# Levels of the chunk's decayed attention: order of operands, neighbours in the diagonal's product, narrower stationary operands

**Profile.** How to read it: one execution, slowest core, us unless ns; L and a number is a source line. 1 busy time by engine, 2 the same in 40 slices (tenths; PEclk the granted TensorE clock), 3 DMA queues, 4 the chain that set the end, 5 groups by cost and what they waited for, 6 DMA issues and landing times.

```text
span 392.6 us, 6547 instructions; the slowest of 8 cores (390.5 to 392.6 us)
## 1 busy us (share of the span) xinstructions
PE 380.8 (97%) x2692; PEld 361.7 (92%) x2692; DVE 242.2 (62%) x403; ACT 203.5 (52%) x269; POOL 83.6 (21%) x52
## 2 busy tenths in 40 slices
PE   8999999999999999999999999999989999999993
PEld 8677999999999999999999999998878898899992
DVE  5779729877477867397657488483648640076333
ACT  4796654399742596913796712977454211220041
POOL 0000030702522002802004500186624300000000
PEclk9999999999999999999999999999999999999997
DMA  7995333223343352060353235795675055599601
GB/s 197 308 318 200 107 123 107 72 76 136 109 124 105 107 164 93 27 214 15 109 174 109 67 109 165 213 272 195 172 230 160 3 135 190 133 317 336 237 2 57
DMA packets 21246, 58.77 MB, mean 150 GB/s; under 512 B 2304, under 2 KB 7424, under 8 KB 21216
## 3 DMA queue, kind: packets, MB, share of 16 engines
q1 hardware_dynamic: 21216, 58.35, 47.0%
HBM read 56.70 MB, written 1.64 MB: 149 GB/s over the span
## 4 chain that ended last, share of the span: by engine, by line
PE 86%; ACT 5%; DMA 3%; DVE 3%; issue 1%; SPq 1%; DVEq 0%; ACTq 0%
PE ps L523 28%; PE ps L495 16%; PE ps L497 16%; PE ps L496 16%; PE ps L789 4%; DMA xraw<-in_x_prefix 3%; PE ps L722 2%; DVE ti L1382 1%; ACT sq L896 1%; ACT xa L877 1%; PE ps L571 1%; PE ps L812 1%; PE ps L565 0%; PE ps L813 0%; PE ps L597 0%
## 5 line engine op out<-in xcount | busy, mean ns | idle before, releaser
L495 PE MATMUL ps<-xa,whi 128*128 128x344 f32 x288 | 94.2, 327 | 1.5 <-DVE xa L1213 1.5
L497 PE MATMUL ps<-xa,wlo 128*128 128x344 f32 x288 | 92.1, 320 | 0.0
L496 PE MATMUL ps<-xa,whi 128*128 128x344 f32 x288 | 91.9, 319 | 0.0
L523 PE MATMUL ps<-xn,raw 128*128 128x136 f32 x640 | 78.0, 279 | 0.0
L523 PEld LDWEIGHTS ps<-xn,raw 128*128 128x128 f32 x640 | 76.8, 190 | 0.5 <-issue 0.4
L495 PEld LDWEIGHTS ps<-xa,whi 128*128 128x128 f32 x288 | 54.1, 188 | 4.3 <-DVE xa L1213 1.9
L496 PEld LDWEIGHTS ps<-xa,whi 128*128 128x128 f32 x288 | 54.1, 188 | 0.0
L497 PEld LDWEIGHTS ps<-xa,wlo 128*128 128x128 f32 x288 | 54.1, 188 | 0.0
L446 POOL TENSOR_TENSOR wlo<-raw,whi 128x1024 fp32r<-128x1024 f32 x10 | 25.3, 2531 | 63.5 <-ACT whi L885 63.5
L1347 DVE SCALAR_TENSOR_TENSOR xc<-xbuf,vec,xc 128x1024 f32<-128x1024 f32 (+1 forms) x48 | 34.8, 795 | 0.0
L450 POOL TENSOR_TENSOR glo<-graw,ghi 128x256 fp32r<-128x256 f32 x8 | 8.9, 1109 | 101.6 <-ACT ghi L965 101.6
(11 more groups left out here) (225 smaller groups left out, 705.1 us busy)
## 6 DMA issues: line engine op xcount, KB each, us to landing
raw<-in_w_tiles SPq DMA_DIRECT2D x72, 512.0 KB, 5.2
lraw<-in_w_tiles SPq DMA_DIRECT2D x16, 512.0 KB, 11.6
xraw<-in_x_prefix SPq DMA_DIRECT2D x4, 896.0 KB, 14.9
rowraw<-in_x_rows SPq DMA_DIRECT2D x14, 256.0 KB, 4.2
graw<-in_w_gates SPq DMA_DIRECT2D x8, 128.0 KB, 3.4
xraw<-in_x_own SPq DMA_DIRECT2D x1, 544.0 KB, 6.0
xf<-in_x_own SPq DMA_DIRECT2D x1, 544.0 KB, 6.4
out_y<-xf SPq DMA_DIRECT2D x2, 272.0 KB, 2.7
```

The source lines that it names most:

```text
L495: pe.matmul(dst, wh, mh, start=first, stop=False)
L496: pe.matmul(dst, wh, ml, start=False, stop=False)
L497: return pe.matmul(dst, wl, mh, start=False, stop=last)
L523: ins = pe.matmul(ps[:, bank, c0:c0 + OWN], w[:, k, :], operand[:, k, :], start=k == 0, stop=k == KT - 1)
```

**Starting point.**

| what | value |
|---|---|
| time, median of 3 runs (lowest to highest) | 394.61 us (394.32 to 395.44) |
| the profiled execution's own time | 394.38 us |
| its span, from the first to the last instruction, slowest core | 392.6 us |
| PE busy (matmul) | 380.8 us, 97% |
| PEld busy (weight loads, overlap PE) | 361.7 us, 92% |
| DVE, ACT, POOL busy | 62%, 52%, 21% |
| granted TensorE clock, 8 cores | 0.995 to 0.998 |
| chain that ended last | PE 86%, ACT 5%, DMA 3%, DVE 3% |

**Reference program.**

```python
g = log_sigmoid(a_lo @ w_a2 + b_a) / GATE_NORM            # per token, head and key dim
b = cumsum(g)                                             # within the chunk
att[t, s] = sum_d q[t, d] * k[s, d] * exp(b[t, d] - b[s, d])   # s <= t
o = att @ v + (q * exp(b)) @ S
S_new = exp(b_last) * S + (k * exp(b_last - b)).T @ v
```

**Modification.**

- Neighbours (m = 1): q of each odd token is multiplied by the decay from its even neighbour and stands beside q itself in a new tile `qlate`. Level 0's product has these 64 columns as well (192 in place of 128; for samples 12 in place of 8), and `keep_level(0)` copies the neighbours from the same product. The m = 1 level is gone, so there are 6 further levels and none after `ya(1)`.
- Order: ScalarE's exponentials and VectorE's operands of the first two levels stand ahead of both engines' stores of M's first half.
- Levels of 64, 32 and 16: each pair of blocks has a matmul of its own, with only the m early tokens as stationary operand and the m late ones as moving operand, in place of one matmul per head with all 128 tokens stationary.

```diff
-        qown = take("qown", [P, HEADS, OWN], F32)
+        qlate = take("qlate", [P, HEADS, 64 + OWN + SLEN // 2], F32)
+        qown = qlate[:, :, 64:64 + OWN]
...
-        LV = len(LEVELS)
+        LV = len(LEVELS) - 1
...
                 if l == 0:
                     pe.wait_ge(s["bown_ok"], HEADS)
                     pe.wait_ge(s["q_ok"], 2)
+                    pe.wait_ge(s["near_ok"], 1)
                     for h in range(HEADS):
-                        pe.matmul(ps[:, 2, h * P:(h + 1) * P], kown[:, h, 0:CHUNK], qown[:, h, 0:CHUNK], start=True, stop=True)
+                        pe.matmul(ps[:, 2 + h // 2, h % 2 * 192:(h % 2 + 1) * 192], kown[:, h, 0:CHUNK], qlate[:, h, 0:64 + CHUNK], start=True, stop=True)
                     for h in range(HEADS):
-                        ins = pe.matmul(ps[quad(h), 3, 256:256 + SLEN], kown[:, h, CHUNK:OWN], qown[:, h, CHUNK:OWN], start=True, stop=True)
+                        ins = pe.matmul(ps[quad(h), 3, 384:384 + 3 * SLEN // 2], kown[:, h, CHUNK:OWN], qlate[:, h, 64 + CHUNK:], start=True, stop=True)
...
                 for h in range(HEADS):
-                    late = src[:, h, 0:CHUNK].rearrange("p (n w m) -> p n w m", w=2, m=m)[:, :, 1, :]
-                    ins = pe.matmul(ps[:, b, h * 64:(h + 1) * 64], src[:, h, 0:CHUNK], late, start=True, stop=True)
+                    if m >= 16:
+                        for n in range(64 // m):
+                            e = 2 * m * n
+                            ins = pe.matmul(ps[e:e + m, b, h * 64 + m * n:h * 64 + m * (n + 1)], src[:, h, e:e + m], src[:, h, e + m:e + 2 * m],
+                                            start=True, stop=True)
+                    else:
+                        late = src[:, h, 0:CHUNK].rearrange("p (n w m) -> p n w m", w=2, m=m)[:, :, 1, :]
+                        ins = pe.matmul(ps[:, b, h * 64:(h + 1) * 64], src[:, h, 0:CHUNK], late, start=True, stop=True)
...
             ya(0)
             ya(1)
-            level(LV)
             for h in range(3):
                 state(h)
...
             rows_hi(7)
+            act.wait_ge(s["near_d"], 1)
+            act.activation(qlate[:, :, 0:64], qlate[:, :, 0:64], ACT.Exp, scale=1.0 / GATE_NORM)
+            act.activation(qlate[:, :, 64 + OWN:], qlate[:, :, 64 + OWN:], ACT.Exp, scale=1.0 / GATE_NORM).then_inc(s["near_e"], 1)
+            level_exp(0)
+            level_exp(1)
             m_store(0)
             m_store(2)
             rows_hi(8)
-            level_exp(0)
             rows_hi(9)
-            level_exp(1)
             level_exp(2)
...
-            level_exp(LV - 1)
             m_store(4)
...
                 if l == 0:
                     dve.wait_ge(s["att_zero"], 1)
-                    dve.copy_predicated(att[:, :, :], ident[:, :].bitcast(U32).rearrange("p (o n) -> p o n", o=1).to_broadcast([P, HEADS, P]),
-                                        ps[:, 2, :].rearrange("p (h n) -> p h n", h=HEADS))
+                    own2, late2 = (ps[:, 2:4, 0:384].rearrange("p b (h n) -> p b h n", h=2)[:, :, :, c] for c in (slice(64, 192), slice(0, 64)))
+                    att4 = att[:, :, :].rearrange("p (b h) n -> p b h n", b=2)
+                    for g in range(2):
+                        dve.copy_predicated(att4[:, g], ident[:, :].bitcast(U32).rearrange("p (o n) -> p o n", o=1).to_broadcast([P, 2, P]), own2[:, g])
                     dve.wait_ge(s["mask_in"], 16)
-                    dve.copy_predicated(atts[:, 0, :], lmask[:, LV, 0:SLEN], ps[:, 3, 256:256 + SLEN]).then_inc(s["lev_kept"], 1)
+                    ins = dve.copy_predicated(atts[:, 0, :], lmask[:, LV + 1, 0:SLEN], ps[:, 3, 384:384 + SLEN])
+                    ins.then_inc(s["near_kept"], 1)
+                    dve.wait_ge(s["near_kept"], 1)
+                    for g in range(2):
+                        dve.copy_predicated(att4[:, g, :, 1:P:2], lmask[:, LV, :].rearrange("p (o n) -> p o n", o=1).to_broadcast([P, 2, 64]), late2[:, g])
+                    dve.copy_predicated(atts[:, 0, 1:SLEN:2], lmask[:, LV + 1, SLEN + SLEN:SLEN + SLEN + SLEN // 2],
+                                        ps[:, 3, 384 + SLEN:384 + SLEN + SLEN // 2]).then_inc(s["lev_kept"], 1)
                     return
...
             dve.memset(att[:, :, :], 0.0).then_inc(s["att_zero"], 1)
+            near = ((qlate[:, :, 0:64], 0, CHUNK), (qlate[:, :, 64 + OWN:], CHUNK, OWN))
+            for dst, c0, c1 in near:
+                ins = dve.tensor_tensor(dst, bown[:, :, c0 + 1:c1:2], bown[:, :, c0:c1:2], ALU.subtract)
+            ins.then_inc(s["near_d"], 1)
             distance(0)
             distance(1)
+            dve.wait_ge(s["near_e"], 1)
+            for dst, c0, c1 in near:
+                ins = dve.tensor_tensor(dst, dst, qown[:, :, c0 + 1:c1:2], ALU.mult)
+            ins.then_inc(s["near_ok"], 1)
+            level_operands(0)
+            level_operands(1)
             m_store(1)
             m_store(3)
-            level_operands(0)
             keep_level(0)
             distance(2)
-            level_operands(1)
...
+            keep_level(LV)
             dve.wait_ge(s["lev_qk"], LV)
...
             out_a(0)
             out_a(1)
-            keep_level(LV)
             dve.wait_ge(s["lev_kept"], LV + 1)
```

More of the change, by code:

```diff
@@ L297, in build @@
             "kt_hi", "kt_lo", "row_hi", "row_lo", "m_part", "m_done", "m_act", "m_dve", "st_ok",
-            "lev_d", "lev_e", "lev_qk", "lev_done", "lev_kept", "att_zero", "qb_d", "qb_e", "qb_ok", "kt_d", "kt_e", "kt_ok", "dlast_ok",
+            "lev_d", "lev_e", "lev_qk", "lev_done", "lev_kept", "near_d", "near_e", "near_ok", "near_kept", "att_zero", "qb_d", "qb_e", "qb_ok", "kt_d", "kt_e", "kt_ok", "dlast_ok",
             "v_ok", "vtr_done", "attd_ok", "vv_ok", "so_done", "so_ok", "ktr_done", "ktT_ok", "o_done", "kv_done", "kv_ok", "kvs_done", "kvs_ok", "st0_in",
@@ L770, in _ @@
                 m_item(j)
+            assert PT - 1 == LV
             def ya(i, between=None):
@@ L1479, in keep_level @@
                     c0 = SLEN + SLEVELS.index(m) * SLEN // 2
-                    ins = kept(atts[:, :, :], lmask[:, LV, c0:c0 + SLEN // 2], ps[:, b, 256:256 + SLEN // 2])
+                    ins = kept(atts[:, :, :], lmask[:, LV + 1, c0:c0 + SLEN // 2], ps[:, b, 256:256 + SLEN // 2])
                 ins.then_inc(s["lev_kept"], 1)
@@ L1515, in _ @@
             dve.wait_ge(s["kt_e"], 1)
-            dve.wait_ge(s["lev_done"], LV)
+            dve.wait_ge(s["lev_done"], LV + 1)
             dve.tensor_tensor(qk[0][:, :, :], kown[:, :, :], dist[0][:, :, :], ALU.mult).then_inc(s["kt_ok"], 1)
@@ L1526, in _ @@
             out_a(1)
-            keep_level(LV)
             dve.wait_ge(s["lev_kept"], LV + 1)
-            dve.copy_predicated(attd[:, :, 0:SLEN], lmask[:, LV, 20:20 + HEADS * SLEN].rearrange("p (h n) -> p h n", h=HEADS),
+            dve.copy_predicated(attd[:, :, 0:SLEN], lmask[:, LV + 1, 20:20 + HEADS * SLEN].rearrange("p (h n) -> p h n", h=HEADS),
                                 atts[:, :, :].to_broadcast([P, HEADS, SLEN])).then_inc(s["attd_ok"], 1)
```

**Predicted.** The prediction took TensorE, busy for 97% of the span, to bound the kernel. Its terms, -1.0 - 1.0 + 0.35 - 0.7, summed to -2.35 us, and it forecast 392.3 us, range 391.2 to 393.9, faster at 0.82.

**After the run.** Faster: a run takes 0.55% less time than it did.

The changed kernel takes 392.25 us (median of 6 runs, 391.19 to 393.13), the kernel before 394.35 us in the same comparison (393.95 to 395.44): a ratio of 0.9945, 95% interval 0.993 to 0.9959, so 1.6 to 2.8 us less by that interval. The profiled execution took 393.13 us, its slowest core 391.3 us.

A forecast was written before the change was run, and what follows sets the result against it.

The forecast's parts named there:

- What leaves TensorE's stream leaves the time: Where the levels interleave with M's products: what leaves TensorE's stream leaves the time one for one, unless a new wait replaces it.
- The wait of 1.02 us goes, with tenths to spare: First pairwise level: operands first let DVE's keep begin near 289.5 us, 2 us long, before TensorE at 292.5; gives 1.0 us.
- The keep of level 0: Before the first pairwise level: DVE's keep of level 0 comes late because its operands follow DVE's stores of M; 1.02 us wait.
- The neighbours' level is worth 1.0 us, level 0's growth costs 0.35: Neighbours' level gone: weight loads of 0.81 us plus sample matmuls, about 1.0; level 0 from 128 to 192 columns: plus 0.35.
- Wide levels shrink from 0.81 us to 0.5, 0.6 and 0.6, 0.7 in all: Wide levels, 0.81 us each by weight loads: about 0.5, 0.6 and 0.6 us with narrow matmuls, minus 0.7 us.
- The strongest way to the other side: Rival in the wide levels: each narrow matmul costs 0.10 us, levels grow by 3.2 us, kernel 396.1 us; slower given 0.05.

**Why the prediction was right, and where it missed.**

The main cause: TensorE bounds this part of the kernel, and the change takes 2.73 us out of its stream between level 0 and the states, one wait and 1.5 us of matmuls (33.09 to 30.36 us, on all cores within 0.02). The new order of the first two levels' operands gave 1.25 us (alone, on the kernel before, it left 31.84 or 31.85 us), the narrow stationary operands 0.81 (with wide ones put back: 31.17 us), and the neighbours in the diagonal's product 0.67 (without them: 31.03 us). Without the new order the other two give less: with the old order put back alone, the stretch was 32.11 us, only 0.98 less than before.

The time fell by less, from 394.35 to 392.25 us, because it is that of the slowest core. The mean span of the eight cores fell by 2.65 us in the profiled executions (391.73 to 389.08), but the slowest core stood 2.2 us above that mean after and 0.9 before; in the median of all six executions after it was 1.3 us. In the profiled execution that core waited 2.5 us for loads in the first 20 us. What held the slowest core in the other executions is not shown.

The prediction was 392.3 us, by four terms of -1.0, -1.0, +0.35 and -0.7 us. Point by point:

1. *What leaves TensorE's stream leaves the time.* Right for each core: the 72 us behind the stretch kept their length within 0.4 us, and no new wait stands in it. The time of the slowest core got 2.1 of the 2.73 us.
2. *The wait of 1.02 us goes, with tenths to spare.* The wait went; VectorE had 0.47 us left before its stores, and the six copies took 1.6 us where 2 were reckoned with. The size was off: 1.25 us, not 1.0. Core 0 of before:

```profile
290.68 0.39 PE L497 MATMUL ps<-xa,rowhl 128*128 128x512 f32 x1
292.09 1.08 PE L722 MATMUL ps<-qk 128*128 128x64 f32 x8 [1.02 <-DVE atts L1464]
292.97 0.48 PE L495 MATMUL ps<-xa,rowhl 128*128 128x512 f32 x1
```

   The first pairwise level began 1.41 us after the start of the matmul ahead of it, where an unhindered one begins 0.23 us after, so 1.18 us were lost and not 1.02: without the wait the level overlaps the end of that matmul by 0.16 us. It also took 0.88 us in place of 0.81; its first weight load stood 0.03 us ahead of its matmul, elsewhere 0.23. The two make 1.18 + 0.07 us.
3. *The keep of level 0 (VectorE's copies out of its product) came late because the operands follow VectorE's stores.* This step missed. The stores ended at 289.16 us, and VectorE then stood idle; ScalarE's queue held it. The kernel before, slowest core:

```profile
287.74 1.26 ACT L1035 ACTIVATE xf<-ps,vec 128x512 f32<-128x512 f32 x2 [4.39 <-PE ps L497]
...
288.90 0.63 ACT L1030 ACTIVATE rowhl<-rowraw 128x512 fp32r<-128x512 f32 x1
...
289.54 1.28 ACT L1127 ACT_TABLE_LOAD   x1
...
290.84 0.42 ACT L1127 ACTIVATE dist<-dist 128x256 f32<-128x256 f32 x1
...
291.16 0.40 ACT L1128 ACTIVATE dist<-dist 128x256 f32<-128x256 f32 x1
...
291.60 0.42 DVE L1454 TENSOR_TENSOR qk<-kown,dist 128x256 f32<-128x256 f32 x1 [2.44 <-ACT dist L1128]
```

   Two stores, a row split (the line that writes `rowhl`), the load of the exponential table (1.28 us) and the exponentials stand ahead of the operands, and VectorE waits 2.44 us for them. Yet the table load alone isn't the cause: loaded early, with all else as before, it left a wait of 1.25 us and a stretch of 33.35 us, because the operands then met two GpSimd subtractions and took 1.01 and 1.50 us in place of 0.42 each. With GpSimd held back as well, the stretch was 31.84 us, the same as by the new order, though the operands still followed VectorE's stores. So the order pays since it takes the exponentials and the operands from behind the stores, where ScalarE's queue or GpSimd holds them, to a place where in the kernel before ScalarE, VectorE and GpSimd stand idle (4.39, 4.58 and 4.88 us).
4. *The neighbours' level is worth 1.0 us, level 0's growth costs 0.35.* Right in mechanism and nearly in size: the level took 1.08 us (318.45 to 319.53 on core 0 before), level 0 grew by 0.41, and the net was 0.67 where 0.65 was forecast. Core 0 of before:

```profile
318.45 1.00 PE L722 MATMUL ps<-qk 128*128 128x64 f32 x8
...
319.53 0.70 PE L789 MATMUL ps<-raw,xf 128*128 128x256 f32 x2
```
5. *Wide levels shrink from 0.81 us to 0.5, 0.6 and 0.6, 0.7 in all.* The sum was nearly right (0.81 measured), the parts were not: eight matmuls of 64 took 0.60 us, sixteen of 32 took 0.38, thirty-two of 16 took 0.31. The narrower the matmuls, the less the level took, though their number doubles each time. All of these levels pass 512 columns (8 x 64, 16 x 32 or 32 x 16) through the array, so from 0.81 to 0.60 us it is the stationary operand of half the width that pays. Against this stands the passage from full to narrow stationary operands: the first narrow one begins 0.31 to 0.32 us after the start of the matmul ahead of it, a full one 0.23, so 0.08 to 0.09 us a level. The Trainium skill, "TensorEngine Tiling (Array Packing)", section "Key Properties", says that a change of the tiling mode drains TensorE, and that separate tiles work in parallel. The trace fits both: weight loads, elsewhere ahead of their matmuls, begin here together with them, after 0.35 or 0.36 us idle; and by an estimate from the trace the narrowest levels pass columns faster than the undivided array does: the states' matmuls with full stationary operands pass 256 columns in 0.22 us each (31 in 6.8 us), which is 0.44 us for 512, and the levels of 32 and 16 took 0.38 and 0.31. In the level of 64 all matmuls write the same 64 partitions, so it can't gain in this way. No run separates shorter weight loads from parallel tiles in the other two.
6. *The strongest way to the other side: 0.10 us for each narrow matmul, 396.1 us.* It did not come: they took 0.01 to 0.075 us each.

The time agrees with the forecast of 392.3 us more closely than its terms do, and that is luck: the stretch gave 0.4 us more than the sum of 2.35, and the slowest core, further above the mean of the cores than before, took about as much back.

**What to carry to other kernels.**

Before moving work off a path, follow the wait back through every engine that feeds it: the engine that is named last (here VectorE, idle for 2.44 us) may itself wait for another's queue, and an operation made earlier may land on a neighbour's work and lose all that it gained. Independent work belongs where all its engines stand idle, not merely earlier. On an engine that is busy throughout, a stretch between two fixed instructions on one core resolves parts of 0.7 us, where whole times of one kernel here lie 1.5 to 2 us apart, and it shows whether the parts add up.

**What the runs showed that was not expected.**

- Two-input VectorE multiplies of 128x256 float32 took 0.42 us with GpSimd quiet and 1.0 to 1.5 us beside its subtractions; loading the exponential table early, 1.28 us out of the way, gained nothing because of it (33.35 us for the stretch, 33.09 before).
- A wait of 1.02 us in the profile cost 1.25 us: 0.16 us more because the level behind it couldn't overlap the matmul ahead, and 0.07 us more in the level itself.
- Thirty-two 16-column matmuls with 16 stationary columns took 0.31 us, half of what eight of 64 took (0.60).
